# One layer of a hybrid trunk on one core: order of the first modulation columns, of the first weight mixing, and of the last sums

**Profile.** One profiled execution on the slowest core, in us unless ns is written; L12 is line 12 of the kernel. 1 busy time (PEld: TensorE's weight loads), 2 busy tenths in 40 slices (PEclk: granted clock), 3 DMA queues, 4 the chain that ended last, 5 costly groups with the idle time before them and its releaser, 6 DMA issues.

```text
span 1639.0 us, 23934 instructions
## 1 busy us (share of the span) xinstructions
PE 1604.5 (98%) x8203; PEld 1313.1 (80%) x8203; DVE 909.3 (55%) x1438; ACT 639.8 (39%) x1311; POOL 267.5 (16%) x286
## 2 busy tenths in 40 slices
PE   6999999999999999999999999999999999999997
PEld 4687878888878777778788878788888888888886
DVE  4586645445545454546652499766666666333424
ACT  4334455555544444444212244333333333232413
POOL 1036561011101010100000013223322220000000
PEclk9999999999999999999999999999999999999999
DMA  9826666665733333423445322322222224643412
GB/s 290 267 90 207 204 192 192 198 183 154 232 99 110 98 109 98 157 91 110 164 145 193 109 59 65 110 82 77 77 77 90 89 70 147 219 167 138 139 45 103
DMA packets 223676, 223.04 MB, mean 136 GB/s; under 512 B 19065, under 2 KB 189186, under 8 KB 223618
## 3 DMA queue, kind: packets, MB, share of 16 engines
q1 hardware_dynamic: 216642, 197.12, 37.8%
q0 software_dynamic: 6976, 25.17, 4.0%
HBM read 163.53 MB, written 60.31 MB: 137 GB/s over the span
## 4 chain that ended last, share of the span: by engine, by line
PE 84%; DVE 8%; POOL 2%; DMA 2%; ACT 1%; issue 1%; SPq 1%; DVEq 0%; POOLq 0%; ACTq 0%
PE pm L1637 21%; PE pm L1651 15%; PE ps L1207 13%; PE pd L1496 11%; PE pm L1207 8%; PE sc L1449 2%; PE tT L1472 2%; PE tT L1461 2%; POOL Xi L1123 1%; PE pm L1549 1%; POOL pr L1121 1%; PE gps L1386 1%; DMA xr<-in_x_dram 1%; DVE est L2303 1%; PE pm L1591 1%
## 5 line engine op out<-in xcount | busy, mean ns | idle before, releaser
L1207 PE MATMUL ps<-act_hi,w_hi 128*128 128x512 f32 x448 | 149.9, 416 | 3.5 <-DVE act_lo L2257 2.2
L2217 DVE TENSOR_TENSOR w_lo<-w_raw,w_hi 128x1024 fp32r<-128x1024 f32 x60 | 74.5, 1241 | 123.7 <-ACT w_hi L1743 112.5
L1207 PE MATMUL ps<-act_lo,w_hi 128*128 128x512 f32 x448 | 138.8, 391 | 0.0
L1207 PE MATMUL ps<-act_hi,w_lo 128*128 128x512 f32 x448 | 138.6, 390 | 0.0
L1651 PE MATMUL pm<-act_hi,w_hi 128*128 128x512 f32 x352 | 137.3, 390 | 0.0
L1651 PE MATMUL pm<-act_hi,w_lo 128*128 128x512 f32 x352 | 137.0, 389 | 0.0
L1651 PE MATMUL pm<-act_lo,w_hi 128*128 128x512 f32 x352 | 137.0, 389 | 0.0
L1637 PE MATMUL pm<-act_hi,w_hi 128*128 128x512 f32 x320 | 124.6, 389 | 0.0
L1637 PE MATMUL pm<-act_hi,w_lo 128*128 128x512 f32 x320 | 124.5, 389 | 0.0
L1637 PE MATMUL pm<-act_lo,w_hi 128*128 128x512 f32 x320 | 124.5, 389 | 0.0
L1496 PE MATMUL pd<-act_hi,w_hi 128*128 128x512 f32 x256 | 111.4, 435 | 0.0
(11 more groups left out here) (373 smaller groups left out, 3467.7 us busy)
## 6 DMA issues: line engine op xcount, KB each, us to landing
w_raw<-in_w_in_dram SPq DMA_DIRECT2D x44, 512.0 KB, 5.2
w_raw<-in_w_ffn_in_dram SPq DMA_DIRECT2D x44, 512.0 KB, 3.7
h_raw<-h_d SPq DMA_DIRECT2D x36, 512.0 KB, 3.4
a_raw<-in_w_ada_dram SPq DMA_DIRECT2D x32, 512.0 KB, 4.2
w_raw<-in_w_ffn_out_dram SPq DMA_DIRECT2D x44, 256.0 KB, 3.8
h_d<-hid SPq DMA_DIRECT2D x21, 512.0 KB, 2.7
pk_d<-pk SPq DMA_DIRECT2D x8, 768.0 KB, 3.7
qkva_d<-est POOLq DMA_DIRECT2D x12, 512.0 KB, 6.3
```

What stands on the lines that cost most here:

```text
L1207: ins = pe.matmul(dst[:, cols], wt[:, ds % 2, k, :], at[:, cols], start=(first and n == 0), stop=(last and n == 2))
L2217: dve.tensor_tensor(w_lo[:, ds % 2], w_raw[:, ds % NR], w_hi[:, ds % 2].bitcast(F32), ALU.subtract)\
```

**Old kernel.**

- median of three runs (range): 1639.16 us (1637.54 to 1639.45)
- the profiled execution's own time: 1640.58 us
- its span in the profile: 1639.0 us
- TensorE busy: 1604.5 us, 98% of the span
- VectorE busy: 909.3 us, 55%
- ScalarE busy: 639.8 us, 39%
- GpSimd busy: 267.5 us, 16%
- mean granted TensorE clock: 0.995 of full
- VectorE, one subtraction 128x512 in SBUF (L2696), median: 684 ns
- GpSimd, one addition of a mixing (L1183), median of 20: 1289 ns

**Task.**

```python
# D_MODEL = SEQ = 1024, FFN_HIDDEN = 2816, one layer, float32
def rmsnorm(x, g):
    y = x * lax.rsqrt(jnp.mean(x * x, axis=-1, keepdims=True) + EPS)
    return y * g

mod = (silu(c) @ w_ada + b_ada)[:, None, :]
sh1, sc1, gt1, sh2, sc2, gt2 = jnp.split(mod, 6, axis=-1)
h = rmsnorm(x, norm1_g) * (1.0 + sc1) + sh1
proj = h @ w_in                       # q, k, v of both branches, gates, a and b
...                                   # chunked attention (ya), gated delta rule (yb)
merged = sigmoid(ga) * (ya @ w_branch_a) + sigmoid(gb) * (yb @ w_branch_b)
x = x + gt1 * (merged @ w_out)
h = rmsnorm(x, norm2_g) * (1.0 + sc2) + sh2
gate, up = jnp.split(h @ w_ffn_in, 2, axis=-1)
x = x + gt2 * ((silu(gate) * up) @ w_ffn_out)
return rmsnorm(x, final_g)
```

**Change tried.** At the start, part 0 of the modulation columns runs on TensorE ahead of the product that spreads the norm's scale, behind 18 small filling products (`beat`) in place of 8; 8 more follow `turn_columns(0)`. ScalarE's copy of part 0 goes ahead of a weight split, and its copies of parts 2 and 3 move behind one more high part each. The load of `wab` goes behind the second load of modulation weights. In the feed-forward part VectorE mixes the weights of block n = 2; GpSimd starts with n = 3, and only once the low parts of the mixed activations are all made. At the end each half's sums are accumulated in one group of PSUM columns, the second half's products of `tmp` go ahead of the transposes, and the last four rows are each scaled half by VectorE and half by ScalarE.

```diff
@@ start: SyncE
             load_ada(0)
-            sp.dma_start(wab[:, :, :], w_in_v[:, :, C_AB:C_AB + AB_COLS]).then_inc(misc_in, 16)
             sp.sem_inc(raw_in[0], 16)
             load_unit(1, 0, w_in_v, C_QKVB + group(1) * P)
             load_ada(1)
+            sp.dma_start(wab[:, :, :], w_in_v[:, :, C_AB:C_AB + AB_COLS]).then_inc(misc_in, 16)
@@ start: TensorE
-            beat(8)
+            beat(18)
+            pe.wait_ge(cs_ready, 1)
+            columns(0)
             pe.wait_ge(diag_ready, 1)
             for t in range(NT):
                 ins = pe.matmul(aS[:, t * P:(t + 1) * P], ones[:, :], dg0[:, t, :], start=True, stop=True)
             ins.then_inc(rb_mm, 1)
-            pe.wait_ge(cs_ready, 1)
-            columns(0)
             pe.wait_ge(vecT_ready, 2)
             pe.wait_ge(consts_ready, 4)
             turn_columns(0)
+            beat(8)
             columns(1)
@@ start: ScalarE
+            copy_columns(0)
             split_hi(1)
-            copy_columns(0)
             for k in range(KT):
-                if k in (2, 3, 5):
-                    copy_columns({2: 1, 3: 2, 5: 3}[k])
+                if k in (2, 4, 6):
+                    copy_columns(k // 2)
@@ feed-forward: GpSimd
-            pool.wait_ge(ss2_mm, 2)
-            with pool.Fori(0, 10) as i:
-                for n in (2, 3):
+            pool.wait_ge(lo_ready, KT + 16 + 4 * MIXED.index(4) + 4)
+            with pool.Fori(0, 9) as i:
+                for n in (3, 4):
                     mix_weights(n, i, wait_apart)
+            mix_weights(21)
@@ feed-forward: VectorE
+            def first_mix():
+                gt, upw = w_raw[:, unit(2, 0) % NR], w_raw[:, unit(2, 1) % NR]
+                for e in range(2):
+                    dve.wait_ge(raw_in[unit(2, e) % NR], raw_count(unit(2, e)))
+                dve.tensor_tensor(s1, upw[:, 0:4], upw[:, 4:8], ALU.add).then_inc(mix_ready, 1)
+                dve.wait_ge(mix_ready, 1)
+                dve.tensor_tensor(s2, s1, gt[:, 0:4], ALU.subtract).then_inc(mix_ready, 1)
+                dve.wait_ge(mix_ready, 2)
+                dve.tensor_tensor(s4, gt[:, 4:8], s2, ALU.subtract).then_inc(mix_ready, 1)
+                dve.tensor_tensor(upw[:, 0:4], gt[:, 0:4], upw[:, 0:4], ALU.subtract).then_inc(mix_ready, 1)
             for c in range(4):
                 turn(1, c, mixed_raw(3, c), mixed_raw(1, c))
+            first_mix()
             first_lo(D_F + 3)
@@ end: TensorE
-            def last_sums(h):
-                pe.wait_ge(sqs_ready, 10 + 3 * h + 3)
-                pe.wait_ge(sum_ready, 6 * NF + 8 + 4 * h + 4)
-                dst = pm[1 + h]
-                for n, src in enumerate((tmp[:, half(h)], est[:, 1, half(h)])):
-                    if n:
-                        pe.wait_ge(sq_ready, 14 + 4 * h + 4)
-                    for t in range(4):
-                        ins = pe.matmul(dst[:, 4 * n + t:4 * n + t + 1], src[:, t * P:(t + 1) * P], ones[:, 0:1],
-                                        start=True, stop=True)
-                ins.then_inc(ss2_mm, 1)
+            def last_sums(h, part):
+                if part == 0:
+                    pe.wait_ge(sqs_ready, 10 + 3 * h + 3)
+                else:
+                    pe.wait_ge(sq_ready, 14 + 4 * h + 4)
+                src = est[:, 1, half(h)] if part else tmp[:, half(h)]
+                for t in range(4):
+                    ins = pe.matmul(pm[1 + h][:, t:t + 1], src[:, t * P:(t + 1) * P], ones[:, 0:1],
+                                    start=(part == 0 and t == 0), stop=(part == 1 and t == 3))
+                if part:
+                    ins.then_inc(ss2_mm, 1)
...
+            last_sums(1, 0)
             for t in (4, 5):
                 last_turn(t, range(6))
-            last_sums(1)
+            last_sums(1, 1)
@@ end: ScalarE and VectorE
-            for t in (6, 7):
-                last_row(t)                     # ScalarE, whole rows
+            for t in (4, 6, 5, 7):
+                last_row(t, half(1))            # ScalarE
-                ch.link(dve.tensor_copy(rt[:, two], sums[:, 4:8]))
-                dve.tensor_tensor(ss[:, two], sums[:, 0:4], rt[:, two], ALU.add).then_inc(ss_read, 1)
+                dve.tensor_scalar(ss[:, two], sums[:, 0:4], 1.0 / D, EPS, ALU.mult, ALU.add).then_inc(ss_read, 1)
                 dve.wait_ge(ss_read, 2 + h + 1)
-                ch.link(dve.tensor_scalar(ss[:, two], ss[:, two], 1.0 / D, EPS, ALU.mult, ALU.add))
+                if h:
+                    last_add(h, 6)
                 last_residual(h, 3)
-                last_add(h, 6)
+                if h == 0:
+                    last_add(h, 6)
                 last_rsqrt(h)
-                for t in ((), (4, 5))[h]:
-                    last_row(t)                 # VectorE, whole rows
+            for t in (4, 6, 5, 7):
+                last_row(t, half(0))            # VectorE
```

More of the change, by code:

```diff
@@ L1003, in _ @@
                     load_x2((t - 21) // 2 + 4)
-            for t in (0, 1, 2, 3, 4, 6, 5, 7):
-                sp.wait_ge(*{0: (row_copied, 1), 1: (row_copied, 2), 2: (row_copied, 3), 3: (row_ready, 1),
-                             4: (row_ready, 2), 5: (row_ready, 3), 6: (row_copied, 4), 7: (row_copied, 5)}[t])
+            for t in range(4):
+                sp.wait_ge(*((row_copied, t + 1) if t < 3 else (row_ready, 1)))
+                sp.dma_start(out[t * P:(t + 1) * P, :], out_row(t)).then_inc(out_stored, 16)
+            for n, t in enumerate((4, 6, 5, 7)):
+                sp.wait_ge(row_ready, 2 + n)
+                sp.wait_ge(row_copied, 4 + n)
                 sp.dma_start(out[t * P:(t + 1) * P, :], out_row(t)).then_inc(out_stored, 16)
@@ L1717, in _ @@
                     if (b, t) == (1, STEPS - LAST):
-                        last_sums(0)
+                        pe.wait_ge(sum_ready, 6 * NF + 12)
+                        last_sums(0, 0)
+                        last_sums(0, 1)
                     if (b, t) == (1, STEPS - LAST + 4):
@@ L2175, in last_scale, with last_row @@
                     .then_inc(xg_ready, 1)
-            def last_row(t):
+            def last_row(t, cols=slice(0, S)):
                 act.wait_ge(rr_ready, 1 + t // 4)
@@ L2181, in last_row @@
                 src = pm[t % 2] if t < 6 else pm[t - 4]
-                act.activation(out_row(t), src[:, :], ACT.Copy, scale=rr[:, t:t + 1]).then_inc(row_copied, 1)
+                act.activation(out_row(t)[:, cols], src[:, cols], ACT.Copy, scale=rr[:, t:t + 1]).then_inc(row_copied, 1)
             for t in range(7, STEPS):
@@ L2835, in last_rsqrt, with last_row @@
                 dve.wait_ge(ss2_mm, 2 + h + 1)
-                ch.link(dve.tensor_copy(rt[:, two], sums[:, 4:8]))
-                dve.tensor_tensor(ss[:, two], sums[:, 0:4], rt[:, two], ALU.add).then_inc(ss_read, 1)
+                dve.tensor_scalar(ss[:, two], sums[:, 0:4], 1.0 / D, EPS, ALU.mult, ALU.add).then_inc(ss_read, 1)
                 dve.wait_ge(ss_read, 2 + h + 1)
-                ch.link(dve.tensor_scalar(ss[:, two], ss[:, two], 1.0 / D, EPS, ALU.mult, ALU.add))
                 rsqrt(ch, dve, ss[:, two], rr[:, two], rt[:, two])
                 dve.sem_inc(rr_ready, 1)
-            def last_row(t):
+            def last_row(t, cols=slice(0, S)):
                 dve.wait_ge(ft_mm, t + 1)
-                dve.tensor_scalar(out_row(t), pm[t % 2][:, :], rr[:, t:t + 1], None, ALU.mult).then_inc(row_ready, 1)
+                src = pm[t % 2] if t < 6 else pm[t - 4]
+                dve.tensor_scalar(out_row(t)[:, cols], src[:, cols], rr[:, t:t + 1], None, ALU.mult).then_inc(row_ready, 1)
             for t in range(7, STEPS):
```

**Effect.** Change in run time: -0.30%.

| | before | after |
|---|---|---|
| median of eight runs (range), us | 1639.55 (1637.54 to 1640.40) | 1634.92 (1633.64 to 1636.47) |
| ratio after to before, 95% interval | | 0.9970 (0.9961 to 0.9979) |
| span of the profiled execution, us | 1639.0 | 1634.9 |
| TensorE busy, us | 1604.5 | 1604.4 |

What follows compares the result with a forecast made beforehand. TensorE is busy for 98% of the span, so the change acts only where it waits. Start -2.0, middle +0.5 and end -0.9 sum to -2.4, from 1639.16 to 1636.8 us, range 1633.8 to 1640.0.

Steps and rivals of the forecast that it cites:

- the likelier class: Whole kernel: a time within 0.2% of before, chance 0.62, against 0.33 for faster and 0.05 for slower by over 0.2%.
- Start: the columns and the copy behind them come off the chain: Start: columns and ScalarE's copy overlap other work, 2.5 us off; about 1.0 us left after longer filling.
- eighteen filling products take 6.0 us and delay the spreading product: Start: scaled from eight in 2.65 us, the filling ends near 27.1, 0.9 later than the spreading product began before.
- a small return in the spreading product: Start: the spreading product may run at the filling products' pace, 2.65 instead of 3.54 us.
- the copies that no longer stand ahead of a needed high part give 1.0 us: Start: ScalarE's copies no longer ahead of a needed high part give perhaps another 1.0 us.
- Middle: contention moved, +0.5 us: Feed-forward: GpSimd's contention moves to VectorE's work for the next block, and VectorE takes four mixings, 2.7 us; +0.5 us.
- End: -0.9 us: End: two VectorE operations saved -0.4, first sums ahead -0.1, split rows start stores about 0.4 us sooner; together -0.9.

Runs made afterwards that it cites:

- the first four experiments: Against the kernel before: start's edits alone 1635.91 us, feed-forward edits alone 1642.34, end's edits alone 1639.51, start's edits with the order undone 1635.64.

**Why the direction was right, and which steps were wrong.**

The forecast was 2.4 us faster (1639.16 to 1636.8) with a range of 1633.8 to 1640.0, and it gave only 0.33 to a gain of over 0.2%. Measured were 1634.92 us, 4.6 us and 0.3% faster: the direction and the range held, the size was too small by half, and the likelier class, within 0.2%, was not what came. At the start, where the gain arose, the sign was luck: the steps that were to bring it brought little or nothing, and what brought most of it was booked as a cost.

**The main cause.** The edits of the start carry the gain: alone they make the kernel 4.6 us faster (0.9972, 0.9961 to 0.9983). The largest single part in them is the filling products, small products whose results nobody reads: 18 in place of 8 in TensorE's wait behind the transposes of x and 8 more in its wait for the second load of modulation weights. Alone they give 2.9 us (0.9981, 0.9972 to 0.9990); added to the moved copies and the later load, which together give nothing (1.0003), they bring 4.9 us against before; taken out of the changed kernel they cost 2.1 us (0.9983, 0.9974 to 0.9992, against 0.9970, 0.9961 to 0.9979).

Part of what they do is read in the granted clock. Over all timed runs its mean is 0.9975 with them alone and 0.9958 in the kernel before. In the profiles the mean clock from 15 to 45 us is 0.94, 0.94, 0.94 and 1.00 in the four kernels with 18 filling products and 0.83, 0.89, 0.89, 0.89 (the kernel before), 0.94 and 0.94 in the six with 8; the difference of the two means is worth 1.7 us of work at full pace (an estimate). The spreading product of eight 128x128 products took 2.05 us, full pace, in all four kernels with 18; in the six with 8 it took 2.05 us twice and else 2.46, 3.07, 3.54 (the kernel before) and 3.66 us. The page "TensorE: Matmul & The Clock Gate" of the Trainium skill says the same in its section "What's actually happening": a monitor sets the array's clock by how busy the array has lately been. By that rule the filling products keep the clock up, and the traces agree: the clock is 1.00 from 19 to 31.5 us in the changed kernel and 0.76 to 0.79 in the windows from 19 to 34 us in the kernel before.

The clock is not shown to be all of it. The 0.0017 of mean clock are 2.8 us only if every lost cycle had held up work. Over 67 timed runs of the kernel before, the time falls by about 0.9 us for each 0.001 of clock (a straight line through them), which makes 0.0017 worth about 1.6 us (an estimate). And from the first product of block 6 of the units (near 60 us) to the first half-size product (near 990 us), where the clock is 1.00 in all ten profiles, the four kernels with 18 filling products took 930.6 to 931.3 us and the six with 8 took 931.8 to 932.6, 1.3 us more in the mean. No run shows why.

**Start: the columns and the copy behind them come off the chain, 2.5 us, of which about 1.0 is left behind the longer filling.** Wrong, in the sum and in the chain. By the forecast's own terms the spreading product would end at 31.65 us (a start at 29.0 and 2.65 us), and the chain it replaces ended at 32.36 before (31.75 and 0.61), which leaves 0.7. And with the order put back and all else of the start left in, the kernel took 1635.64 us against 1635.91. In the changed kernel what the first product of the units waits for is the second load of modulation weights and the columns made from it, which end at 37.2 us; the low part that the new order brings forward is ready by 34.3. The forecast followed the chain of before and did not ask what ends last once that chain is shorter.

**Start: eighteen filling products take 6.0 us and delay the spreading product.** Wrong, and the step that missed most. Their length was scaled from eight in 2.65 us, which had run partly at the lower clock; eighteen took 4.18 us at full clock, and 4.84 and 5.00 us in two kernels where the clock was low as they began. They were booked as a cost of 0.9 us, with a small return in the spreading product, when they are the largest part of the gain.

**Start: the copies that no longer stand ahead of a needed high part give 1.0 us.** The mechanism is right: the stretch from the first product of the units to block 6 fell from 23.5 to 22.3 us with the copies alone moved. In time, alone, it gave nothing measurable (0.9997, 0.9987 to 1.0008), though 1.0 us lies inside that interval. With the filling products in, the rest of the start's edits (copies, load, order) is worth the difference of 0.9981 and 0.9972, about 1.5 us, whose intervals overlap.

**Middle: contention moved, +0.5 us.** The mechanism held; the size is right in the profiles of before and after and too small in the timed runs of these edits alone. In the profiles the stretch from the first to the last half-size product grew from 385.9 to 386.3 us. Alone the edits cost 1.8 us (1.0012, 1.0003 to 1.0021), with the forecast at the edge of the interval. GpSimd's mixing no longer meets the low parts of the activations (four take 2.73 us and not 5.84), and VectorE then waits 1.38 us for a product, so part of the time won there is lost; the mixing meets more of the next block's low parts instead (five slow ones in place of three, 1.6 us more, the slowest 1.78 us against 0.68 for one alone). TensorE's wait for the late sum grows from 2.39 to 3.87 us: it comes to the wait 1.0 us sooner, 0.6 of it from a wait for a ScalarE copy that is gone, and leaves it 0.4 later. The forecast left out 0.6 us that are won ahead of this, where the second half's norm factors no longer meet GpSimd. It also gave the clock no term. Behind this wait the clock is at one half for about 3 us in the kernel before and in the changed kernel alike; in the profile of these edits alone it was 0.50 for 6 us, and the mean clock over its runs was the lowest of all, 0.9945 against 0.9960. That is the likely place of the rest of the 1.8 us, but no run isolates it. The section "SBUF: two separate sides" of the page "SBUF — State Buffer" of the Trainium skill states that a VectorE operation with two SBUF inputs and a GpSimd operation that reads SBUF exclude each other for a whole instruction. The trace agrees: low parts from SBUF took up to 1.78 us beside GpSimd, while sums read from PSUM stayed at 0.69.

**End: -0.9 us, from fewer VectorE operations, first sums going ahead and split rows.** Right in kind, 1.4 us in the traces: two groups of four sums take 0.79 and 0.80 us, the first of them ahead of the transposes, in place of 1.96 in one go (0.4 us; 0.1 was forecast), two VectorE operations are gone (0.4, as forecast), and the halved rows and earlier stores give 0.5 (0.4 forecast). Timed alone it is 1.0 us, not clear of noise (0.9994, 0.9985 to 1.0003).

**What stays open.** The three parts add up to -3.8 us (-4.6, +1.8, -1.0) and the whole measured -4.6, within the intervals. But the changed kernel without filling products is still 2.8 us faster than before, though the moved copies and load give nothing and the middle costs 1.8; whether the new order, by putting the columns into idle time, then does part of what the filling products do was not tried, and its profile does not show it (block 6 starts at 61.58 us, before 61.43; but that was the slowest of its eleven runs, 1640.5 us). Nor is it settled why, between 75 and 950 us, where no line changed, the changed kernel wins another 0.8 us: one wait for a low part of weights is 1.2 us before and 0.2 after, while other waits moved by 0.3 to 0.4 either way. And where in the timed runs the clock is lost is open, as only one execution of each kernel has a profile.

**What to carry to other kernels.**

Before an idle stretch of TensorE is shortened, look at the granted clock of what comes after it: a few filling products in a wait that stays anyway can be worth more than a reordered chain. Price products by rows at the clock they will have, not by rows at the clock they had. And follow the second longest chain too: what the change frees is worth only the distance to the next thing that lands last, here a load at 33.7 us.

**What the runs showed of the hardware that was not expected.**

A wait of the same length does not always cost the clock. At the late sum, the kernels with the middle part as before waited 2.36 to 2.41 us. With the moved copies alone the clock stayed up, as these windows show:

```profile
1028.00:1031.00 3.00, 2.57 (x11) 2.14 (x12) 2.92 (x4) 0.28 (x1) 1.70 (x2) 1.00 0.60 175
1031.00:1034.00 3.00, 3.00 (x15) 2.47 (x14) 2.80 (x4) 1.16 (x2) 2.31 (x2) 1.00 0.00 0
```

In the kernel before it fell:

```profile
1029.00:1032.00 3.00, 2.39 (x6) 1.91 (x7) 2.97 (x4) 0.46 (x1) 1.61 (x2) 0.59 0.62 175
1032.00:1035.00 3.00, 3.00 (x13) 2.43 (x12) 2.36 (x5) 0.71 (x2) 2.31 (x2) 0.84 0.00 0
```

The stretch from the first to the last half-size product is 384.4 us in the one and 385.9 in the other, 1.5 us for a fall or none. Of the seven profiles with this part as before, five show the fall and two do not. The spread of one kernel's runs goes with the clock too: of the 26 runs of before beside the first four experiments, those at a mean clock of 0.998 took 1638.7 to 1639.2 us, those at 0.994 1642.3 and 1643.1. In between the two go together less closely: those at 0.997 took 1637.6 to 1640.8 us.
